# The mixer's opening in another order: softplus in the first stage, sample projections and column copies ahead

### Which function is being tuned?

```python
q, k, v, z, xbc, dt_raw, g_a, g_b = _split(rmsnorm(x, norm1) @ w_in)
xp = concat([conv_prev, xbc], axis=1)          # three earlier rows first
y = sum(xp[:, i:i + L] * w[i] for i in range(4))
xbc = silu(y + bias)                           # x, B, C of the mixer
dt = softplus(dt_raw + dt_bias)                # log(1 + exp(.))
a = -exp(a_log)
a_cs = cumsum(dt * a)                          # per chunk of 128 tokens
# chunked scan with exp(differences of a_cs), state carried from chunk to chunk
```

### Which lines change?

The exponential and the logarithm of dt move from the start of phase B to ScalarE's part of phase A, after the second sample step. In phase B the sample projections come after the second projection instead of after the third convolution, on TensorE, in the order of banks, and with their copies on VectorE. On GpSimd the column copies of the first two tiles come right after `carry` is set, each later one two tiles ahead, and the copies into `md` with the load of the first sample state after the fifth tile.

```diff
 (phase A, ScalarE, samp(m); the new branch is m == 2)
+                        else:
+                            act.wait_ge(padded, "dt")
+                            act.wait_ge(dt_step, 16)
+                            e.activation(out=dt_all[:, :, :], in_=dt_all[:, :, :], func=AF.Exp).then_inc(*dt_exp.up("exp"))
+                            act.wait_ge(dt_exp, "exp")
+                            e.activation(out=dt_all[:, :, :], in_=dt_all[:, :, :], func=AF.Ln, bias=1.0).then_inc(*dt_exp.up("ln"))
 (phase B, ScalarE, ahead of the tiles)
-                    act.wait_ge(dt_step, 16)
-                    e.activation(out=dt_all[:, :, :], in_=dt_all[:, :, :], func=AF.Exp).then_inc(*dt_exp.up("exp"))
-                    act.wait_ge(dt_exp, "exp")
-                    e.activation(out=dt_all[:, :, :], in_=dt_all[:, :, :], func=AF.Ln, bias=1.0).then_inc(*dt_exp.up("ln"))
 (phase B, order of the banks)
             for n in range(AHEAD):
                 take("P", *PR[n])
+                if n == 1:
+                    take("sp", 0)
+                    take("sp", 1)
                 if n:
                     take("Q", *PR[n - 1])
...
-                if n == 3:
-                    take("sp", 0)
-                    take("sp", 1)
 (phase B, TensorE)
                     for n in range(AHEAD):
                         conv_proj(*PR[n])
+                        if n == 1:
+                            for half, blks in halves:
+                                wait_bank(pe, "sp", half)
+                                for a, blk in enumerate(blks):
+                                    for kc in range(8):
+                                        i = e.matmul(bank("sp", half)[:, a * 64:(a + 1) * 64], lhsT=wx[:, kc, blk * 128:(blk + 1) * 128], rhs=hT[:, kc, SC0:SC0 + 64],
+                                                     start=(kc == 0), stop=(kc == 7))
+                                i.then_inc(*sproj.up(half))
                         if n:
                             conv_mm(*PR[n - 1])
...
-                        if n == 3:
-                            for half, blks in halves:
...
 (phase B, VectorE)
                     for n in range(AHEAD):
-                        if n:
-                            add_one(*PR[n - 1])
-                            conv_out(*PR[n - 1])
-                        if n == 3:
+                        if n == 0:
                             for half, blks in halves:
                                 k = len(blks)
                                 dve.wait_ge(sproj, half)
                                 e.tensor_copy(out=raws[:, blks[0]:blks[0] + k, 48:112], in_=bank("sp", half)[:, 0:k * 64].rearrange("p (a c) -> p a c", a=k)).then_inc(*sraw.up(half))
+                        if n:
+                            add_one(*PR[n - 1])
+                            conv_out(*PR[n - 1])
 (phase B, GpSimd)
                     e.memset(carry[:, :, :], 0.0).then_inc(*zeroed.up("carry"))
+                    pool.wait_ge(zeroed, "carry")
+                    head(*PR[0])
+                    head(*PR[1])
                     e.memset(hst, 0.0).then_inc(*zeroed.up("hst"))
                     e.memset(hst_bf, 0.0).then_inc(*zeroed.up("hst_bf"))
-                    for b in range(2):
-                        i = e.tensor_copy(out=heads(md[b], 8), in_=SEL.unsqueeze(2).to_broadcast([128, 8, 128]))
-                    i.then_inc(*zeroed.up("md"))
-                    pool.wait_ge(zeroed, "md")
-                    load_h0b(0)
                     for n in range(AHEAD):
-                        head(*PR[n])
                         tail(*PR[n])
+                        if n + 2 < AHEAD:
+                            head(*PR[n + 2])
+                        if n == 4:
+                            for b in range(2):
+                                i = e.tensor_copy(out=heads(md[b], 8), in_=SEL.unsqueeze(2).to_broadcast([128, 8, 128]))
+                            i.then_inc(*zeroed.up("md"))
+                            pool.wait_ge(zeroed, "md")
+                            load_h0b(0)
```

More of the change, by code:

```diff
@@ L219, in build_program @@
         dt_step = signal("dt_add", range(NTL))
+        dt_exp = signal("dt_exp", ["exp", "ln"])
         def phase_A():
@@ L1068, in phase_B @@
             zeroed = signal("b_zeroed", ["dA3", "ones", "carry", "hst", "hst_bf", "md"])
-            dt_exp = signal("dt_exp", ["exp", "ln"])
             dA_set = signal("dA_set", [0, 1, 2, "x"])
```

### Where does the old version spend its time?

How to read it: one execution, slowest core, us unless ns; L and a number is a source line. 1 busy time by engine, 2 the same in 40 slices (tenths; PEclk the granted TensorE clock), 3 DMA queues, 4 the chain that set the end, 5 groups by cost and what they waited for, 6 DMA issues and landing times.

```text
span 1226.6 us, 23102 instructions; the slowest of 8 cores (1218.9 to 1226.6 us)
## 1 busy us (share of the span) xinstructions
PE 1128.7 (92%) x7358; PEld 565.5 (46%) x7492; DVE 647.8 (53%) x1128; ACT 468.3 (38%) x846; POOL 438.3 (36%) x596
## 2 busy tenths in 40 slices
PE   0699997999999799889999999999999999999994
PEld 0345544545554455444444554444444444444441
DVE  1367662578888768312223555245444444453557
ACT  2577553667777555222222533211111111111243
POOL 3302902045555554133222223333333333333253
PEclk9999997999999999999999999999999999999998
DMA  9894012112323473069512803441617171715024
GB/s 184 193 199 76 36 43 41 40 20 46 46 36 54 69 90 40 18 85 103 129 53 73 185 2 53 100 72 51 105 35 138 35 138 35 138 39 99 19 120 164
DMA packets 103869, 98.16 MB, mean 80 GB/s; under 512 B 26991, under 2 KB 85871, under 8 KB 103720
## 3 DMA queue, kind: packets, MB, share of 16 engines
q0 software_dynamic: 54480, 38.31, 24.8%
q1 hardware_dynamic: 49272, 58.36, 16.3%
HBM read 111.93 MB, written 24.63 MB: 111 GB/s over the span
## 4 chain that ended last, share of the span: by engine, by line
PE 53%; issue 1%; DVE 1%; ACT 1%; POOL 0%; POOLq 0%; DVEq 0%; ACTq 0%
PE bank L2290 19%; PE bank L2326 17%; PE bank L2269 5%; PE bank L2232 3%; PE bank L2240 3%; PE bank L2244 3%; PE bank L2236 2%; PE bank L2348 1%; PE bank L2256 1%; DVE arena L2497 1%; PE bank L2315 1%; ACT arena L2414 0%; ACT arena L2382 0%; DVE arena L2514 0%; DVE arena L2473 0%
## 5 line engine op out<-in xcount | busy, mean ns | idle before, releaser
L2290 PE MATMUL bank<-arena 128*128 128x512 bf16 (+1 forms) x1256 | 234.6, 343 | 2.9 <-ACT arena L2382 1.6
L2326 PE MATMUL bank<-arena 128*128 128x512 bf16 x998 | 223.8, 379 | 6.8 <-DVE arena L2497 4.4
L2557 POOL TENSOR_TENSOR arena<-arena 128x512 bf16<-128x512 bf16 x128 | 134.8, 1055 | 222.6 <-ACT arena L2394 222.6
L2394 ACT ACTIVATE arena<-bank 128x512 bf16<-128x512 f32 (+1 forms) x136 | 79.5, 585 | 351.9 <-PE bank L2290 347.8
L2497 DVE TENSOR_TENSOR arena<-arena,bank 128x512 f32<-128x512 f32 x256 | 174.5, 687 | 68.4 <-PE bank L2326 66.2
L2290 PEld LDWEIGHTS bank<-arena 128*128 128x128 bf16 x1280 | 108.1, 98 | 122.5 <-issue 4.3
L2326 PEld LDWEIGHTS bank<-arena 128*128 128x128 bf16 x1024 | 97.7, 98 | 122.9 <-issue 7.2
L2514 DVE SCALAR_TENSOR_TENSOR arena<-arena,bank 128x128 f32<-128x128 f32 x128 | 36.0, 343 | 149.8 <-PE bank L2348 149.6
L1275 PE MATMUL bank<-arena 128*128 128x512 bf16 x378 | 93.0, 389 | 1.9 <-PEq L406 1.5
L2571 POOL TENSOR_TENSOR arena<-arena 128x512 bf16<-128x512 f32 (+1 forms) x29 | 28.9, 1005 | 98.3 <-DVE arena L2436 73.8
L530 PE MATMUL bank<-arena 128*128 128x512 bf16 (+1 forms) x264 | 62.4, 387 | 1.1 <-DVE arena L756 0.4
(11 more groups left out here) (245 smaller groups left out, 1786.3 us busy)
## 6 DMA issues: line engine op xcount, KB each, us to landing
arena<-xin SPq DMA_DIRECT2D x32, 512.0 KB, 10.7
arena<-w_up POOLq DMA_DIRECT2D x8, 1024.0 KB, 14.7
arena<-w_down POOLq DMA_DIRECT2D x8, 1024.0 KB, 19.7
arena<-sssm SPq DMA_DIRECT2D x16, 512.0 KB, 6.1
nss<-arena SPq DMA_DIRECT2D x16, 512.0 KB, 3.7
yout<-arena SPq DMA_DIRECT2D x16, 512.0 KB, 2.6
gzd<-arena SPq DMA_DIRECT2D x16, 256.0 KB, 2.1
arena<-sssm POOLq DMA_DIRECT2D x16, 256.0 KB, 4.7
```

Source lines behind the costliest of these rows:

```text
L2290: i = e.matmul(banks[6 + m % 2][:, o:o + n], lhsT=wup[p % 2][:, kc, f * 128:(f + 1) * 128], rhs=hT[:, kc, c0:c0 + n], start=(kc == 0), sto ...
L2326: i = e.matmul(banks[down_bank[m]][:, :], lhsT=upT[k % 2][:, f, j0:j0 + 128], rhs=wdn[p % 2][:, f, half * 512:(half + 1) * 512], start=(f ...
L2394: e.activation(out=rl[m % 2][:, 0:c], in_=banks[6 + m % 2][:, 0:c], func=AF.Relu).then_inc(*rl_set.up(k, w))
L2557: i = e.tensor_tensor(out=upT[k % 2][:, w, 0:n], in0=r[:, 0:n], in1=r[:, 0:n], op=ALU.mult)
```

### How fast was the old version?

| | |
|---|---|
| time, median of 3 runs | 1226.28 us |
| lowest run | 1225.23 us |
| the profiled execution: time, and span of its slowest core | 1228.17 us, 1226.6 us |
| span of the eight cores | 1218.9 to 1226.6 us |
| granted TensorE clock, mean of each core | 0.981 to 0.987 |
| busy, share of the span | PE 92%, DVE 53%, ACT 38%, POOL 36% |

### What did the forecast say?

TensorE bounds the mixer's opening, then ScalarE's split takes over. The split starts 5 to 6 us earlier, less 1 to 2 us for a low clock: 1226.3 minus 4 is 1222.3 us, range 1217.5 to 1228.

### Did it help?

About level: a run takes 0.2% less time than it did.

The changed kernel takes 1225.22 us in the median of 20 runs, the kernel before 1227.24 us; the ratio is 0.998, 95% interval 0.9973 to 0.9986. That is about 2.5 us of 1226, a small gain that is clear of the noise. The forecast was 4 us.

The account below looks back on a forecast made before the run.

Parts of the forecast that it names:

- The idle gap: Ahead of the first convolution: TensorE's idle 3.16 us, waiting for GpSimd's column copy, goes, but none of TensorE's work does.
- The clock's share: Behind the gap: at clock 1.00 instead of 0.51, about 7 us instead of 12.7; split starts 5 to 6 us earlier.
- a low clock behind the new wait: After TensorE's wait for the fourth projection's eviction: takes 1 to 2 us off the gain if the low clock returns.
- The second limit: At the split: ScalarE needs 8.8 us before evicting the fourth projection; TensorE arrives 3 us early, waits about 2.5 us.
- The softplus: Softplus moved to the first stage: it and its table load leave engines that were not last; no size given.
- The later md copy: GpSimd's md copy comes later, but the transfers behind it, from 222.76, had some 15 us to spare.
- The other side: Strongest contrary case: the clock falls anyway in the small matmuls and again at the new wait, giving 1231 us.
- its two terms: Sample matmuls also at half rate, 2 us more; the new wait sets the clock down a second time, 4 us more.
- the eight full-speed matmuls "at 218 us": Cited for the full clock: 0.22 us per matmul, against 0.43 us for one of 512 columns behind the gap.

### Why the prediction had the right mechanism and the wrong size

**The outcome.** The change made the kernel about 2.5 us faster (ratio 0.998, 0.9973 to 0.9986) where 4 us were forecast. The main cause of the gain is that TensorE no longer stands idle for 3.2 us, waiting for GpSimd's column copy, ahead of the first convolution, and that most of the low clock behind this gap went with it: from the first convolution to the start of the split (ScalarE's and VectorE's split of the cumulative sums into bf16 parts) it took 9.9 us on six cores and 14.2 on two, and takes 8.0 to 8.2 us on seven and 9.7 on one. The convolution itself starts only 0.5 us earlier, so most of the gain is clock. The main reason that it is so small is that the 96 sample matmuls (2.96 us) were put into this gap, away from a place where they filled another wait. With only them put back, the kernel came to 0.995 (0.9932 to 0.9969) of the time before, a gain of about 6 us.

**The idle gap: right.** TensorE has no wait there any more. But the sample matmuls fill it, so the first convolution starts only about 0.5 us earlier (8.2 to 8.4 us after the mixer's start, from 8.8). With the sample matmuls put back it starts at 5.4 to 6.0 us. GpSimd's early copies and the sample matmuls do much the same thing for the gap: with GpSimd's old order and the sample matmuls ahead, at most 0.96 us of wait was left, and the ratio was 0.9985 (0.9976 to 0.9994), not told apart from the whole change.

**The clock's share: the step that failed.** The prediction read a granted clock of 0.51 over 12.7 us behind the gap, took about 5.7 us as the price of it, let the split start 5 to 6 us earlier, and took off 1 to 2 us for a low clock behind the new wait. Both terms had the right sign, but one of them had the wrong size, and which one depends on the cores that one goes by.

In the mean of the eight cores the split starts 3.1 us earlier (19.7 to 16.6 us after the mixer's start), not 5 to 6. Only cores 2 and 3 had the long low stretch (0.51 and 0.56); the other six had 0.87 in the same window, started the split at 18.7 us, and for them the change is worth 2.2 us. The stretch behind the split became 0.6 us longer, so 2.5 us are left.

On the latest core of each kernel, the one that the metric goes by if the cores begin alike, the split does start 5.0 us earlier (22.9 to 23.0 us before, 17.9 after), as forecast. There the term that was too small is the second one: from the split to the samples' convolution it took 14.3 us before and takes 16.9 after, 2.6 us more instead of 1 to 2, so 2.4 us are left.

The runs do not decide between the two ways of counting. For the core that was read: in 20 of the 23 runs of the kernel before, the slowest core was one with a mean clock of 0.981 to 0.983, as cores 2 and 3 have in the trace; 51 of the 184 cores of these runs have it, and their spans are 4.3 us longer than the others'. So the slowest core was nearly always one with a long low stretch, as far as the mean clock tells. For the mean: with the cores' spans averaged over all runs, the four further kernels are 4.9, 1.0, 3.0 and 3.9 us shorter than the kernel before (sample matmuls put back; GpSimd's order put back; softplus put back; fifth projection twice), and their openings end 4.7, 1.3, 2.3 and 3.3 us earlier in the mean. By their ratios the run times fell by 6.1, 1.8, 2.8 and 4.9 us, in three of the four between the shift of the mean and that of the latest core (7.1, 3.2, 2.3 and 5.6 us). What holds either way is that the slowest core's stretch was taken as the gain of the kernel, though another core comes last once it is gone.

The Trainium skill, in "TensorE: Matmul & The Clock Gate", section "What's actually happening", says that the monitor which sets the clock runs freely and does not restart with the kernel, so that the point at which the clock changes varies. The trace agrees that the same instructions meet different clocks in one execution: from the first convolution to the split they took 9.9 us on six cores and 14.2 on two.

**The second limit: right.** ScalarE takes 8.7 to 8.8 us from the split's start to the eviction of the fourth projection, in both kernels, and TensorE now waits for it. The prediction put the new wait for it at 2.5 us; it is 2.12 to 2.28 us on all eight cores. The loss by a low clock behind it, put at 1 to 2 us, was 1.7 us on three cores, 3.0 us on one and nothing on the other four, 1.0 us in the mean. As the stretch from the split to the samples' convolution is otherwise 0.4 us shorter than before (14.0 instead of 14.3 us), it became 0.6 us longer in the mean. Projecting the fifth tile twice, 1.7 us of useless work in this wait, cut it to 0.26 to 0.57 us, held the clock behind it at 1.00 on all cores, and gave a ratio of 0.996 (0.9945 to 0.9976).

**The softplus: right.** It was said to leave engines that were not last. With the exponential and logarithm back in the mixer the ratio was 0.9977 (0.9962 to 0.9991), the same as with the whole change. This is shown only with the sample matmuls ahead of the first convolution. With them put back, the softplus's table load delays ScalarE's first eviction, and the first convolution waits 0.24 to 0.38 us for it on six cores.

**The later md copy: right.** The transfers behind it now start 37.5 us after the mixer's start (224.99 on core 4) instead of 32.2, and no core's TensorE waits for a transfer from there up to 420 us.

**The other side.** The case that the clock falls in the sample matmuls too and the kernel gets 5 us slower did not come about: they took 2.96 us on all eight cores. The low clock behind the new wait was there, but on half of the cores. The 1231 us named for this case do not follow from its two terms: 2 and 4 us make 1228.3 on top of the forecast and 1232.3 on top of the time before. One row was also misplaced: the eight full-speed matmuls "at 218 us" start at 216.27 us; their 1.90 us bear out the 0.22 us each.

### What carries over to other kernels?

When an idle gap is closed in two ways at once, by an earlier producer and by work moved into it, one is wasted, and the work is missing where it stood before: look there for a wait that it was filling. Before a stretch at the low clock is priced, read the same stretch on every core: the slowest core's page is the one most likely to show an unlucky clock, and once that core is faster another comes last. A wait of TensorE whose end another engine's chain sets has room for work; here 1.7 us of it cost nothing and kept the clock up.

### What did the hardware show beyond that?

An idle gap of the same length does not bring the same clock. Behind the gap of 3.15 us core 0 of the kernel before ran its next four matmuls at full speed (1.02 us) and met the low clock only in the projection at 203.19 us (2.60 us for eight), while core 2 ran them in 1.86 us and stayed low for 12.7 us. A shorter wait, 2.05 to 2.28 us, was followed by a low clock on 14 of 24 cores in three kernels, one of 0.26 to 0.57 us by none of eight. Yet a gap is not needed either: with the sample matmuls put back, TensorE waited at most 0.38 us ahead of the first convolution, and on five of eight cores it still took 9.9 us instead of 8.2 from there to the split. Which core gets which stays open; no run here sets it.

Moving the softplus to the first stage costs a table load rather than saving one. The first timeline is ScalarE before (core 2), the second after (core 4):

```profile
190.61 1.28 ACT L1590 ACT_TABLE_LOAD   x1 [0.33 <-PEq L406]
...
201.29 1.28 ACT L1523 ACT_TABLE_LOAD   x1 [4.42 <-PE bank L1285]
```

```profile
177.47 1.28 ACT L675 ACT_TABLE_LOAD   x1
...
181.43 1.28 ACT L653 ACT_TABLE_LOAD   x1 [2.24 <-PE bank L531]
...
191.26 1.28 ACT L1520 ACT_TABLE_LOAD   x1 [4.01 <-PE bank L1281]
```

There are three where two were: one for the logarithm, one for the next tanh, and one more at the start of the mixer. The first lies ahead of 2.24 us in which ScalarE was idle. The other two come only when TensorE has released the work behind them, so that work starts 1.28 us later. The mixer's first eviction starts 4.3 to 5.0 us after the mixer's start instead of 3.4 to 3.9, but the second ends at 6.1 to 6.3 us in both kernels, and in the changed one TensorE waits for neither. The mixers do not begin later for the load in the first stage (188.4 us in the mean, 189.3 before). The Trainium skill, in "ScalarE: Activation LUTs", section "What ACT_TABLE_LOAD costs", gives about 1283 ns for one load, and the trace has 1.28 us each. The page adds about 1380 ns for a drain at each switch; here the neighbours of the load at 177.47 us lie 0.08 us before it and 0.02 us behind it, so no such time shows.
